# One decoder step in fp32 on one core: sample sums of layer 1 by fours, a sample projection in column groups, and one sample product later

### What is the reference?

```python
def mem_attend(q, mem_kv):
    s = jnp.einsum('bthe,bmhe->bhtm', q, mem_kv[:, :, 0], preferred_element_type=jnp.float32)
    p = jax.nn.softmax(s, axis=-1)
    return jnp.einsum('bhtm,bmhe->bthe', p, mem_kv[:, :, 1].astype(jnp.float32)).astype(q.dtype)
...
    q = rms_norm(mq.reshape(b, t, MEM_HEADS, HEAD_DIM), mem_q_g) * (HEAD_DIM ** -0.5)
    mem_out = mem_attend(q, mem_kv).reshape(b, t, D_MEM) * jax.nn.silu(mg)
    out = jnp.concatenate([dil_out, mem_out], axis=-1) @ w_out
    return x + out
```

### What does the change do?

Four things are done. In layer 1 the sums of four slabs are issued together after the fourth is joined, where before two went together; layer 0 keeps pairs. The sample projection uses the unsplit 8 rows in fp32, four 128-column parts in four column groups of one bank, against the high and the low part of the weights; before, the rows were split in high and low halves 32 columns apart and the two results were added. The helpers of that split fall away on ScalarE and VectorE. The samples' read of combined chunks in the shared stage stands one product later.

```diff
@@ -848,7 +848,7 @@
             RAW_READS[j * PN + 2 * TP - 1] = (j * F + 1, range(HK))
             if j == LASTP:
                 RAW_READS[j * PN + 4 * TP + 3] = (j * F + 5, range(0, 2))
-            RAW_READS[j * PN + 4 * TP + 6] = (j * F + 5, range(2 * (j == LASTP), HK))
+            RAW_READS[j * PN + 4 * TP + 7] = (j * F + 5, range(2 * (j == LASTP), HK))
             RAW_READS[j * PN + 5 * TP + 5] = (j * F + 6, range(HK))
         reads_until = {(phase, c): n + 1 for n, (phase, cs) in enumerate(RAW_READS[at] for at in sorted(RAW_READS)) for c in cs}
 
...
-        self.cat = core.sb(st, f"{tag}_cat", [P, self.KO, LOW + S], F32R)
+        self.cat = core.sb(st, f"{tag}_cat", [P, self.KO, LOW + S])
...
@@ -2621,6 +2619,10 @@
 
         at = 2 * LOW * part + LOW * odd
         return self.bank(slice(at, at + S), slice(part * C // 2, (part + 1) * C // 2))
+
+    def projected_at(self, h):
+
+        return self.bank(slice(h * LOW, h * LOW + S), slice(0, HD))
 
     def soft(self, rows, cols):
         return self.core.ps[rows, self.SOFT, cols]
@@ -2696,10 +2698,11 @@
         if v == 0:
             pe.wait_ge(self.sel_made, 1)
             if self.conv:
-                pe.wait_ge(self.rows_lo, 1)
+                pe.wait_ge(self.rows_copied, 1)
         elif b == 0:
             pe.wait_ge(self.gated, GATES - 1)
-        if b % 2 == 0:
+        seqs = 2 if self.conv else 4
+        if b % seqs < seqs - 1:
             return
         pe.wait_ge(self.joined, self.joins_until(v))
         if kind == "dil" and b == S - 1:
@@ -2707,13 +2710,12 @@
             for h in range(H):
                 pe.matmul(self.gathered_at(h // 2, 0)[:, h % 2 * HD:(h % 2 + 1) * HD],
                           self.core.ident[0:self.HS, h * S:(h + 1) * S], self.nv[:, :], start=False, stop=False)
-        for part in range(2):
-            for odd in range(2):
-                n = b - 1 + odd
-                m = pe.matmul(self.gathered_at(part, odd), self.sel[:, n * S:(n + 1) * S],
-                              self.unit(v - 1 + odd)[2][:, 0, part * C // 2:(part + 1) * C // 2], start=(b == 1),
-                              stop=(b == S - 1))
-        m.then_inc(self.gathered, 2)
+        for n in range(b + 1 - seqs, b + 1):
+            for part in range(2):
+                m = pe.matmul(self.gathered_at(part, n % 2), self.sel[:, n * S:(n + 1) * S],
+                              self.unit(v - b + n)[2][:, 0, part * C // 2:(part + 1) * C // 2], start=(n < 2),
+                              stop=(n >= S - 2))
+        m.then_inc(self.gathered, seqs)
 
     def turn_og(self, pe):
         pe.wait_ge(self.gated, GATES * len(self.kinds))
@@ -2726,22 +2728,21 @@
 
     def project(self, pe, half):
         if half:
-            pe.wait_ge(self.y_begun, 1)
+            pe.wait_ge(self.y_added, 1)
         else:
-            pe.wait_ge(self.og_lo, 1)
+            pe.wait_ge(self.og_copied, 1)
         for k in range(self.KO):
-            w_hi, w_lo = self.operands.wo(k, half)
-            acc = self.bank(slice(0, LOW + S), slice(0, C))
-            pe.matmul(acc, self.cat[:, k, :], w_hi, start=(k == 0), stop=False)
-            m = pe.matmul(acc, self.cat[:, k, :], w_lo, start=False, stop=(k == self.KO - 1))
+            for part, w in enumerate(self.operands.wo(k, half)):
+                for h in range(H):
+                    m = pe.matmul(self.projected_at(h), self.cat[:, k, 0:S], w.bitcast(F32)[:, h * HD:(h + 1) * HD],
+                                  start=(k == 0 and part == 0), stop=(k == self.KO - 1 and part == 1))
         m.then_inc(self.projected, 1)
 
 
-    def rows_high(self, act):
-        act.wait_ge(self.zeroed, 2)
+    def copy_rows(self, act):
         act.wait_ge(self.rows_turned, 1)
         act.activation(self.cat[:, 0:KD, 0:S], self.bank(slice(0, P), slice(0, KD * S)).rearrange(
-            "p (k s) -> p k s", s=S), ACT.Copy).then_inc(self.rows_hi, 1)
+            "p (k s) -> p k s", s=S), ACT.Copy).then_inc(self.rows_copied, 1)
 
     def width(self, kind):
         return MEM if kind == "mem" else 3 * P + 3
...
-
-    def copy_low(self, act, half):
-        act.wait_ge(self.projected, half + 1)
-        if half:
-            act.wait_ge(self.y_added, 1)
-        act.activation(self.low, self.bank(slice(LOW, LOW + S), slice(0, C)), ACT.Copy).then_inc(self.low_copied, 1)
+                       ACT.Copy).then_inc(self.og_copied, 1)
 
 
     def setup(self, dve):
-        dve.memset(self.cat.bitcast(F32)[:, :, :], 0.0).then_inc(self.zeroed, 1)
         dve.memset(self.sel[:, :], 0.0).then_inc(self.zeroed, 1)
-        dve.wait_ge(self.zeroed, 2)
+        dve.wait_ge(self.zeroed, 1)
         dve.memset(self.sel[:, 0:S * S:S + 1], 1.0).then_inc(self.sel_made, 1)
-
-    def rows_low(self, dve):
-        dve.wait_ge(self.rows_hi, 1)
-        dve.tensor_tensor(self.cat[:, 0:KD, LOW:LOW + S], self.bank(slice(0, P), slice(0, KD * S)).rearrange(
-            "p (k s) -> p k s", s=S), self.cat[:, 0:KD, 0:S], ALU.subtract).then_inc(self.rows_lo, 1)
 
     def new_products(self, dve):
...
@@ -2855,21 +2843,13 @@
         og = self.og[kind].rearrange("s (h e) -> s h e", h=H)
         dve.tensor_tensor(og, og, self.gates[kind], ALU.mult).then_inc(self.gated, 1)
 
-    def og_low(self, dve):
-        chunks, cols = self.og_cols()
-        dve.wait_ge(self.og_hi, 1)
-        dve.tensor_tensor(self.cat[:, chunks, LOW:LOW + S],
-                          self.bank(slice(0, P), cols).rearrange("p (k s) -> p k s", s=S),
-                          self.cat[:, chunks, 0:S], ALU.subtract).then_inc(self.og_lo, 1)
-
     def add(self, dve, half):
         dve.wait_ge(self.projected, half + 1)
-        dve.wait_ge(self.low_copied, half + 1)
         dve.wait_ge(self.xs_in, 16)
-        xs = self.xs[:, half, :]
-        dve.tensor_tensor(xs, self.bank(slice(0, S), slice(0, C)), xs, ALU.add).then_inc(self.y_begun, 1)
-        dve.wait_ge(self.y_begun, half + 1)
-        dve.tensor_tensor(xs, self.low, xs, ALU.add).then_inc(self.y_added, 1)
+        for h in range(H):
+            xs = self.xs[:, half, h * HD:(h + 1) * HD]
+            m = dve.tensor_tensor(xs, self.projected_at(h), xs, ALU.add)
+        m.then_inc(self.y_added, 1)
 
 
```

More of the change, by code:

```diff
@@ L2572, in open @@
             self.keys.open(st, {"mem": self.ring}, {"mem": [self.qb[:, n, :] for n in range(2)]})
-            self.low = core.sb(st, f"{tag}_low", [S, C])[:, :]
+            core.sb(st, f"{tag}_low", [S, C])
         else:
@@ L2578, in open @@
             self.xs = spare0[0:S, 6:8, C:2 * C]
-            self.low = spare1[0:S, 6, C:2 * C]
             self.qn, self.kn, self.vn = (core.sb(st, f"{tag}_{n}", [HS, 3, HD]) for n in ("qn", "kn", "vn"))
@@ L2588, in open @@
             self.outputs(st)
-        self.cat = core.sb(st, f"{tag}_cat", [P, self.KO, LOW + S], F32R)
+        self.cat = core.sb(st, f"{tag}_cat", [P, self.KO, LOW + S])
         self.sel = core.sb(st, f"{tag}_sel", [P, S * S])
         names = ("v_in0 v_in1 v_in2 v_in3 rows_in gates_in xs_in zeroed sel_made weighed joined gathered "
-                 "rows_turned rows_hi rows_lo s_turned maxed biased exped inverted scaled "
-                 "p_turned p_copied gated og_turned og_hi og_lo projected low_copied y_begun y_added y_out")
+                 "rows_turned rows_copied s_turned maxed biased exped inverted scaled "
+                 "p_turned p_copied gated og_turned og_copied projected y_added y_out")
         self.sems = sems = core.sems(st, tag, names)
         (self.rows_came, self.gates_in, self.xs_in, self.zeroed, self.sel_made, self.weighed, self.joined,
-         self.gathered, self.rows_turned, self.rows_hi, self.rows_lo, self.s_turned,
+         self.gathered, self.rows_turned, self.rows_copied, self.s_turned,
          self.maxed, self.biased, self.exped, self.inverted, self.scaled, self.p_turned, self.p_copied,
-         self.gated, self.og_turned, self.og_hi, self.og_lo, self.projected, self.low_copied, self.y_begun,
-         self.y_added, self.y_out) = sems[4:]
+         self.gated, self.og_turned, self.og_copied, self.projected, self.y_added, self.y_out) = sems[4:]
         self.v_in = sems[0:4]
@@ L2772, in og_cols, with copy_og @@
         return slice(self.KO - len(self.kinds) * H, self.KO), slice(0, len(self.kinds) * H * S)
-    def og_high(self, act):
+    def copy_og(self, act):
         chunks, cols = self.og_cols()
-        act.wait_ge(self.zeroed, 2)
         act.wait_ge(self.og_turned, 1)
         act.activation(self.cat[:, chunks, 0:S], self.bank(slice(0, P), cols).rearrange("p (k s) -> p k s", s=S),
-                       ACT.Copy).then_inc(self.og_hi, 1)
-    def copy_low(self, act, half):
-        act.wait_ge(self.projected, half + 1)
-        if half:
-            act.wait_ge(self.y_added, 1)
-        act.activation(self.low, self.bank(slice(LOW, LOW + S), slice(0, C)), ACT.Copy).then_inc(self.low_copied, 1)
+                       ACT.Copy).then_inc(self.og_copied, 1)
```

(14 more changed lines are left out.)

### What does the profiler show before the change?

The page is one execution under the profiler, slowest core; times in us unless marked ns, Lnnn a source line. Parts: engine busy times, 40 slices in busy tenths (PEclk is TensorE's granted clock), DMA queues, the critical chain, the costliest instruction groups (busy, mean ns, idle before and its releaser), DMA issues.

```text
span 2729.6 us, 40796 instructions
## 1 busy us (share of the span) xinstructions
PE 2710.2 (99%) x14618; PEld 2262.0 (83%) x14618; DVE 1785.8 (65%) x3894; ACT 1118.5 (41%) x3355; POOL 384.5 (14%) x610
## 2 busy tenths in 40 slices
PE   9999999999999999999999999999999999999999
PEld 7788888888887888878888888888888889998887
DVE  7685766668678744435575667867674766777764
ACT  7533231212325324215434353532332349876632
POOL 0001010100100000000102032333424223210000
PEclk9999999999999999999999999999999999999999
DMA  8486545655676734324266676787768789757642
GB/s 281 145 251 208 186 154 180 200 185 170 200 244 213 216 117 147 108 101 147 88 249 231 208 267 221 270 281 260 248 237 281 255 316 327 232 178 265 208 159 85
DMA packets 292625, 567.71 MB, mean 208 GB/s; under 512 B 32432, under 2 KB 91760, under 8 KB 292424
## 3 DMA queue, kind: packets, MB, share of 16 engines
q1 hardware_dynamic: 257032, 462.31, 52.0%
q0 software_dynamic: 35392, 102.80, 10.4%
HBM read 432.28 MB, written 132.72 MB: 207 GB/s over the span
## 4 chain that ended last, share of the span: by engine, by line
PE 90%; DVE 5%; DMA 2%; ACT 1%; issue 1%; SPq 0%; DVEq 0%; ACTq 0%
PE ps L130 26%; PE ps L132 26%; PE ps L131 26%; PE ps L4099 2%; PE ps L3702 2%; PE ps L1375 1%; PE ps L4108 1%; PE ps L3740 1%; PE ps L2416 1%; PE ps L3685 1%; DMA a_raws<-w_mem_dram 1%; PE ps L3001 1%; PE ps L3006 1%; PE ps L228 1%; DMA tok_b_dram<-shared_o 0%
## 5 line engine op out<-in xcount | busy, mean ns | idle before, releaser
L130 PE MATMUL ps<-b_wp,b_sring 128*128 128x512 f32 x640 | 250.7, 392 | 0.0
L131 PE MATMUL ps<-b_wp,b_sring 128*128 128x512 f32 x640 | 249.1, 389 | 0.0
L132 PE MATMUL ps<-b_wp,b_sring 128*128 128x512 f32 x640 | 249.0, 389 | 0.0
L130 PE MATMUL ps<-a_sring,a_wp 128*128 128x512 f32 x512 | 199.3, 389 | 0.0
L132 PE MATMUL ps<-a_sring,a_wp 128*128 128x512 f32 x512 | 199.3, 389 | 0.0
L131 PE MATMUL ps<-a_sring,a_wp 128*128 128x512 f32 x512 | 199.2, 389 | 0.0
L130 PE MATMUL ps<-b_wp,b_xthi 128*128 128x512 f32 x480 | 188.3, 392 | 0.0
L131 PE MATMUL ps<-b_wp,b_xthi 128*128 128x512 f32 x480 | 186.9, 389 | 0.0
L132 PE MATMUL ps<-b_wp,b_xtlo 128*128 128x512 f32 x480 | 186.7, 389 | 0.0
L1190 DVE TENSOR_TENSOR shared_o<-ps,b_spare 128x512 f32<-128x512 f32 x160 | 109.8, 686 | 113.6 <-PE ps L132 94.5
L1022 ACT ACTIVATE ps<-shared_o 128x128 f32<-128x128 f32 x390 | 103.5, 265 | 163.4 <-DVE shared_o L1190 146.3
(11 more groups left out here) (488 smaller groups left out, 6892.9 us busy)
## 6 DMA issues: line engine op xcount, KB each, us to landing
b_sring<-sums_dram SPq DMA_DIRECT2D x160, 512.0 KB, 5.1
a_sring<-sums_a_dram SPq DMA_DIRECT2D x128, 512.0 KB, 5.0
b_raws<-w_b_dram SPq DMA_DIRECT2D x176, 256.0 KB, 4.3
a_raws<-w_a_dram SPq DMA_DIRECT2D x140, 256.0 KB, 4.3
kv_dram<-shared_o POOLq DMA_DIRECT2D x96, 256.0 KB, 3.8
tok_b_dram<-shared_o POOLq DMA_DIRECT2D x96, 256.0 KB, 4.5
front<-tok_b_dram SPq DMA_DIRECT2D x96, 256.0 KB, 3.6
front<-grp_dram SPq DMA_DIRECT2D x48, 260.0 KB, 4.3
```

The lines of the kernel that those rows point to most:

```text
L130: pe.matmul(acc, a_hi, b_hi, start=first, stop=False)
L131: pe.matmul(acc, a_hi, b_lo, start=False, stop=False)
L132: return pe.matmul(acc, a_lo, b_hi, start=False, stop=last)
```

### How long did it take before?

| what | value |
|---|---|
| time, median of 3 (lowest to highest) | 2731.07 us (2728.98 to 2731.32) |
| profiled execution | 2731.4 us, span 2729.6 us |
| busy TensorE, VectorE, ScalarE | 99%, 65%, 41% |
| chain that ended last, share of TensorE | 90% |
| granted TensorE clock | 9 or more tenths in all 40 slices |
| sample projection, one 128x512 matmul | 0.39 us, started every 0.23 us |
| ScalarE's copy of probabilities (L3327) | 0.59 us |
| four 128x128 full-precision matmuls in column groups (L1375, both records of each) | started every 0.22 us |

### Did it help?

The kernel now needs 0.56% more time.

| | before | after |
|---|---|---|
| median of 6 | 2729.90 us | 2745.32 us |
| lowest to highest | 2728.98 to 2731.32 | 2743.22 to 2747.30 |
| ratio after/before | | 1.0056, 95% interval 1.0046 to 1.0066 |
| profiled execution, span | 2731.4 us, 2729.6 us | 2743.2 us, 2741.4 us |
| TensorE's first product of layer 1's output stage | 2444.8 us | 2440.3 us |

The change costs 15.4 us by the medians. The two traces differ by less, 11.8 us, as the one before is of its slowest execution (2731.32 us) and the one after of its fastest (2743.22 us): in them the kernel after is 4.5 us ahead when layer 1's output stage begins and loses 16.3 us in it.

A forecast was written before the change was run, and what follows sets the result against it. TensorE, busy for 99% of the span, was taken as the bound, so time moves only with its work or waits. Sum: 2731.1 + 7.8 + 2 x 4.6 - 3.5 = about 2744.6; predicted 2744 us, range 2738 to 2749.

The forecast's parts named there:

- main cause: Layer 1's output stage: summing four slabs at once frees value-ring slots a tile later, so slabs 6, 10 and 14 load late.
- chain of waits: Beside TensorE in layer 1: sums, slab transfer, ScalarE's scaling, then its copy of probabilities; 7.8 us late, then 4.6 us twice.
- savings: TensorE's work and waits: merged sums, projection and later read of combined chunks together about -3.5 us.
- statement on the queue: Layer 1's load queue: the next loads, held behind the late slabs, land before TensorE would get to them; no cost given.
- size of the three waits: TensorE at slabs 6, 10 and 14 in layer 1: 7.8 us, then 4.6 us each.
- median landing times: Slab loads in layer 1: transfer taken as 7.2 us for slab 6 and 5.2 us for slabs 10 and 14.
- the first may land sooner: Slab loads in layer 1: first transfer of two may beat the median; 2744 us said instead of about 2744.6.
- held loads land in time: Layer 1's load queue: loads held behind the late slabs land before TensorE would get to them; no cost given.
- later read of combined chunks: Shared stage: reading one product later should remove the 2.5 us in which TensorE waits for VectorE.
- merged sums: Layer 1's sums in groups of four spare TensorE four entries of about 0.2 us.
- the projection about even: Projection on TensorE: 80 wide products become 80 groups of four quarter-wide full-precision ones side by side, about even in time.

### Why was the prediction right?

The forecast was 2744 us, 2738 to 2749; measured were 2745.32 us, 15.4 us more than the 2729.90 us before. The main cause and the chain of waits were right. That the total came out within 1.3 us is in part luck: the waits were 6.6 us shorter than forecast, a fall of the clock that the forecast did not have cost 5.5 us, and of 3.5 us of savings the medians show 1.0 us. One statement on the queue holds only in part.

**Main cause, right.** Summing layer 1's slabs by four releases ring slots a tile late; slabs 6, 10 and 14 are then loaded too late for ScalarE, which scales the slab before it copies the probabilities that TensorE's products need. This is what makes the change slower. The changed kernel waits three times on that copy, 10.4 us in all, and runs more slowly for a while behind each wait, 5.5 us in all; the kernel before never waits on it. With sums by two put back the kernel took 2728.92 us; with sums by two and only the release signal given by four, 2745.36 us. The late release makes the loss. The loss also needs the orders behind it: with the scaling put behind the copy the kernel took 2739.61 us, and with the slabs also queued behind the next tile's loads 2729.18 us, sums by four and late release kept.

**The size of the three waits, too large.** The forecast took 7.8, 4.6 and 4.6 us, 17.0 us in all, with median landing times of 7.2 and 5.2 us. Idle were 5.07, 2.73 and 2.63 us. The mis-sized term is the transfer: the chain of work that ended last has 5.01 us for slab 6, and for slab 10 scaling starts 3.9 us after the load is issued (2562.73 to 2566.62). Two slabs are loaded together, and the wait ends with the first, where the median counts both. The forecast said that the first may land sooner and took 0.6 us off its total for it. For slab 6 this explains 0.7 us of 2.2 us, as before the change the first of the two landed after 6.5 us; why it now landed in 5.01 us was not tested. A smaller part is TensorE's own way from the sums to the products: it grew by 0.4 us with the two more slabs (0.98 us for 0.55 us), which the forecast counted on the new chain alone. The scaling (3.61 us) and the copy were as taken.

**The clock behind a wait, missed.** The forecast priced idle time alone. After each wait the granted clock over the next stretch was 0.58, 0.67 and 0.56 where it had been 1.00, and the three tiles with a wait and the three behind them took 5.5 us in all beyond the idle time. This filled nearly what the waits lacked: 10.4 + 5.5 = 15.9 us against 17.0 us. It is an effect of the idle time and not of the loads: with products of no use in the idle stretches the clock stayed at 1.00 at a DMA share of 0.61 to 1.01, and the 16 products took 2.05 us and not 3.51 us. But idle time does not always have it: with sums by two and the late release the clock stayed at 1.00 behind a wait of 3.07 us. The Trainium skill, "TensorE: Matmul & The Clock Gate", section "What's actually happening", names these two rates, 1.2 and 2.4 GHz, with the lower one for an idle array; by the rate of the products (started 0.43 us and 0.23 us apart, with the scaling put behind the copy) the trace agrees.

**The held loads land in time: true only behind the first chain.** The forecast said that the queries and groups held in the queue behind the slabs land before TensorE gets to them. In the changed kernel no wait shows them, because TensorE was late already. Once the scaling, put behind the copy, no longer held TensorE, they came too late: TensorE waited 4.1 us on the queries and 3.0 us on work that follows the groups, and the kernel took 2739.61 us. It did not change the total, but it hid that mending the first chain alone wins only 5.7 us.

**The savings, larger than the runs show.** The forecast had 3.5 us: 2.5 us for the later read of combined chunks, 0.8 us for merged sums, the projection about even. TensorE's wait for VectorE's chunks, 2.5 us, is gone, and the shared stage is 3.0 us shorter in the trace after (746.7 for 749.7 us), 2.3 us in that with sums by two. The merged sums save nothing that shows. A sum of four slabs takes 0.98 us where two sums of two took 1.10 us, but with both orders changed, the scaling's and the slab loads', where TensorE did not wait, a tile with such a sum and one without took 17.55 + 16.64 = 34.19 us, against 17.10 + 17.11 = 34.21 us for two tiles with a sum of two before. A half of layer 1's projection takes 3.61 us and not 3.70 us, even as forecast: the next work starts 0.22 us after the last group of four quarter-wide matmuls, and the groups start 0.22 us apart. The Trainium skill, "TensorE: Matmul & The Clock Gate", section "The mechanism" under "Packing small matmuls", says that tiles of the array work side by side; the 0.22 us agree. The kernel with all but the merged sums is 1.0 us faster by its medians, with an interval that holds zero and, at its edge, the 3.5 us.

### What carries over to other kernels?

When an instruction that frees a buffer is moved or merged, follow the buffer: which load waits for it, which engine waits for the load, and what stands behind that engine's wait in its own order. Then do the same for the queue, as everything behind the blocked load is held too. Work that depends on a late load belongs behind whatever the bottleneck engine needs, on the engine and in the queue; here those two orders took back all 15 us without touching the merge.

### What did the runs show of the hardware that was not expected?

- A wait of TensorE can cost more than its idle time. In the changed kernel the work behind the waits of 5.07, 2.73 and 2.63 us ran at half pace for a while: 16 products took 1.56 us more after the first, and 1.7 to 1.9 us beyond the idle time were lost with each.
- The length of the wait did not decide it. The clock fell behind waits of 2.63 and 2.73 us here and of 1.96 us with the scaling put behind the copy; it stayed full behind one of 1.92 us in that same kernel, of 3.07 us with sums by two and late release, and of 2.87 us with sums by four alone. What decides stays open.
- Filling the wait with products of no use keeps the clock up, but the output stage gained only 1.7 us of 5.5 us. 1.8 us went into waits on VectorE, which had itself stood idle 5.51 us behind the same late scaling in one of the tiles.
